# Eight turns of backward and forward planning for the instruction order of an 8-core decoder step

### What does this kernel compute?

```python
def _trunk(x, p, lru_h_past, lru_conv_past, ffn_conv_past, weights):
    ...
    h = x
    for i in range(DEPTH):                       # DEPTH = 2, D_MODEL = 1024, D_FF = 3072
        xn = rmsnorm(h, norm_mix[i])
        if i % N_MIXERS == 0:
            y, h_last, tail = lru_mixer(xn, ...)  # in-projection, causal conv, gates, scan, out-projection
            ...
        else:
            y, v = gmlp_mixer(xn, ...)
            ...
        h = h + y
        y, tail = conv_ffn(rmsnorm(h, norm_ffn[i]), ffn_conv_past[i], ffn_w_up[i],
                           ffn_conv_w[i], ffn_conv_b[i], ffn_w_down[i])
        ffn_conv_new.append(tail)
        h = h + y
        gate = jax.nn.sigmoid(rmsnorm(h, norm_ple[i]) @ ple_w_gate[i])
        h = h + gate * (p[i] @ ple_w_proj[i])
    out = rmsnorm(h, norm_final)
    ...

def conv_ffn(xn, past, w_up, conv_w, conv_b, w_down):
    up = xn @ w_up                                    # (B,T,2*D_FF)
    g, u = jnp.split(up, 2, axis=-1)
    gc, tail = causal_dwconv(g, past, conv_w, conv_b)
    return (jax.nn.gelu(gc) * u) @ w_down, tail
```

### What was edited?

`order` becomes a loop of up to eight turns. A forward turn is the old list scheduler. After it, a backward pass schedules the same nodes from the end, on the same engines, latest first, with the forward turn's end times as priorities, and the start that it finds for a node becomes its due time in the next forward turn. This holds for matmul groups too, whose due times were the recorded order before. Of all forward turns the one with the earliest planned end is emitted. The forward turn can also hand out PSUM banks, to buffers of a new class `PBuf`; the kernel still allots its banks by `Banks`, out of plain `Buf` objects. Costs, recorded operations and dependences are as before.

```diff
+class PBuf(Buf):
+    __slots__ = ("users", "bank", "left", "nodes")
+
+    def __init__(self):
+        Buf.__init__(self, "ps")
+        self.users = []
+        self.bank = None
+        self.left = 0
+        self.nodes = None
...
+NBANKS = 8
+TURNS = 8
...
+        for b in {id(b): b for b in list(reads) + list(writes)}.values():
+            if isinstance(b, PBuf):
+                if not b.users:
+                    self.pbufs.append(b)
+                b.users.append(op)
...
+        for b in self.pbufs:
+            b.nodes = list({of[x.seq].seq: of[x.seq] for x in b.users}.values())
+            b.nodes[0].opens.append(b)
+            for nd in b.nodes:
+                nd.uses.append(b)
+        best = None
+        out = None
+        rest = 0
+        for turn in range(TURNS):
+            try_out, end, held = self.forward(nodes)
+            if best is None or end < best[0] - 0.01:
+                best = (end, try_out, held, [(nd, nd.start, nd.end) for nd in nodes])
+                rest = 0
+            else:
+                rest += 1
+            print("turn", turn, round(end, 2))
+            if turn + 1 < TURNS:
+                self.backward(nodes)
+        end, out, held, times = best
+        for nd, nd.start, nd.end in times:
+            pass
+        for b, bank, before in held:
+            b.bank = bank
+            if before is not None:
+                b.users[0].preds = b.users[0].preds + [x for x in before.users if x.eng != "pe"]
+        self.out = out
+        print("nominal end", end)
+        for e in ENGS:
+            lst = []
+            for nd in out[e]:
+                lst.extend(nd.ops)
+            for i, op in enumerate(lst):
+                op.pos = i
+            self.ops[e] = lst
+
+    def forward(self, nodes):
         for nd in nodes:
             nd.left = len(nd.preds)
+            nd.ready = 0.0
...
+            bf = min(banks)
+            t = None
+            e = None
+            for en in ENGS:
+                lst = avail[en]
+                if lst:
+                    if en == "pe":
+                        r = min([max(x.ready, bf) if x.opens else x.ready for x in lst])
+                    else:
+                        r = min([x.ready for x in lst])
+                    if free[en] > r:
+                        r = free[en]
+                    if t is None or r < t:
+                        t = r
+                        e = en
+            assert t < 1e8, "no bank"
             pick = None
+            lim = t + 1e-6
             for x in avail[e]:
-                if x.ready <= t + 1e-6:
+                if x.ready <= lim and (bf <= lim or not x.opens):
                     k = x.due
-                    if e == "act" and x.table is not None and tables[0] is not None and not (x.table & tables[0]):
+                    if e == "act" and x.table is not None and tables is not None and not (x.table & tables):
                         k += TABLE_SLACK
-                    k = (k, x.seq)
-                    if pick is None or k < pick[0]:
+                    if pick is None or k < pick[0] or k == pick[0] and x.seq < pick[1].seq:
                         pick = (k, x)
             x = pick[1]
...
+            for b in x.opens:
+                k = banks.index(min(banks))
+                b.bank = k
+                held.append((b, k, last[k]))
+                last[k] = b
+                banks[k] = 1e9
+            for b in x.uses:
+                b.left -= 1
+                if b.left == 0:
+                    banks[b.bank] = max([nd.end + (0.0 if nd.eng == "pe" else HOP) for nd in b.nodes])
...
+        return out, max(free.values()), held
+
+    def backward(self, nodes):
+        T = max(nd.end for nd in nodes)
+        for nd in nodes:
+            nd.left = len(nd.succs)
+            nd.bound = T
+        avail = {e: [] for e in ENGS}
+        free = {e: T for e in ENGS}
+        tables = None
+        bus = T
+        for nd in nodes:
+            if nd.left == 0:
+                avail[nd.eng].append(nd)
+        todo = len(nodes)
+        while todo:
+            t = None
+            e = None
+            for en in ENGS:
+                lst = avail[en]
+                if lst:
+                    r = max([x.bound for x in lst])
+                    if free[en] < r:
+                        r = free[en]
+                    if t is None or r > t:
+                        t = r
+                        e = en
+            pick = None
+            lim = t - 1e-6
+            for x in avail[e]:
+                if x.bound >= lim:
+                    k = x.end
+                    if e == "act" and x.table is not None and tables is not None and not (x.table & tables):
+                        k -= TABLE_SLACK
+                    if pick is None or k > pick[0] or k == pick[0] and x.seq > pick[1].seq:
+                        pick = (k, x)
+            x = pick[1]
+            avail[e].remove(x)
+            dur = x.dur
+            if e == "act" and x.table is not None:
+                if tables is not None and (x.table & tables):
+                    tables = x.table & tables
+                else:
+                    tables = x.table
+                    dur += TABLE_COST
+            start = t - dur
+            free[e] = start
+            x.due = start
+            todo -= 1
+            for (q, at) in x.preds.values():
+                if at < 0:
+                    bb = start
+                elif q.eng == e and not q.ops[0].is_dma:
+                    bb = start + at
+                else:
+                    bb = start + at - HOP - (PE_TAIL if q.eng == "pe" else 0.0)
+                if q.ops[0].is_dma and at >= 0:
+                    bb -= q.lat * 0.75 + 2.0
+                if bb < q.bound:
+                    q.bound = bb
+                q.left -= 1
+                if q.left == 0:
+                    avail[q.eng].append(q)
```

More of the change, by code:

```diff
@@ L48 @@
 class Node:
-    __slots__ = ("eng", "seq", "ops", "preds", "succs", "dur", "lat", "table", "due", "left", "ready", "end")
+    __slots__ = ("eng", "seq", "ops", "preds", "succs", "dur", "lat", "table", "due", "left", "ready", "end",
+                 "start", "opens", "uses", "bound")
     def __init__(self, eng, seq):
@@ L64, in __init__ @@
         self.end = 0.0
+        self.start = 0.0
+        self.opens = []
+        self.uses = []
+        self.bound = 0.0
 HOP = 0.12
@@ L81, in __init__ @@
         self.ngroup = 0
+        self.pbufs = []
     def add(self, eng, fn, reads=(), writes=(), dma=False, key=None, cost=0.1, table=None, lat=0.0, order=()):
@@ L168, in order @@
                     q.due = min(q.due, nd.due + max(at, 0.0) - q.dur - q.lat - (HOP if at >= 0 else 0.0))
+        for b in self.pbufs:
[33 more added lines that the diff above has]
+    def forward(self, nodes):
         for nd in nodes:
             nd.left = len(nd.preds)
+            nd.ready = 0.0
+        for b in self.pbufs:
+            b.left = len(b.nodes)
+            b.bank = None
         avail = {e: [] for e in ENGS}
         free = {e: 0.0 for e in ENGS}
-        tables = [None]
+        tables = None
         bus = 0.0
+        banks = [0.0] * NBANKS
+        last = [None] * NBANKS
+        held = []
         out = {e: [] for e in ENGS}
@@ L201, in order @@
             if e == "act" and x.table is not None:
-                if tables[0] is not None and (x.table & tables[0]):
-                    tables[0] = x.table & tables[0]
+                if tables is not None and (x.table & tables):
+                    tables = x.table & tables
                 else:
-                    tables[0] = x.table
+                    tables = x.table
                     dur += TABLE_COST
-            start = t
-            free[e] = start + dur
+            free[e] = t + dur
+            x.start = t
             if x.ops[0].is_dma:
-                bus = max(bus, start + 1.5) + x.lat * 0.75
+                bus = max(bus, t + 1.5) + x.lat * 0.75
                 end = bus + 0.5
             else:
-                end = start + dur + (PE_TAIL if e == "pe" else 0.0)
+                end = t + dur + (PE_TAIL if e == "pe" else 0.0)
             x.end = end
@@ L216, in order @@
             todo -= 1
+            for b in x.opens:
[8 more added lines that the diff above has]
+                    banks[b.bank] = max([nd.end + (0.0 if nd.eng == "pe" else HOP) for nd in b.nodes])
+            dma = x.ops[0].is_dma
             for (s, at) in x.succs:
                 if at < 0:
-                    rr = start + dur
-                elif s.eng == e and not x.ops[0].is_dma:
+                    rr = t + dur
+                elif s.eng == e and not dma:
                     rr = end - (PE_TAIL if e == "pe" else 0.0)
```

### What did one profiled run look like?

The page is one execution under the profiler, slowest core; times in us unless marked ns, Lnnn a source line. Parts: engine busy times, 40 slices in busy tenths (PEclk is TensorE's granted clock), DMA queues, the critical chain, the costliest instruction groups (busy, mean ns, idle before and its releaser), DMA issues.

```text
span 1716.6 us, 35680 instructions; the slowest of 8 cores (1709.9 to 1716.6 us)
## 1 busy us (share of the span) xinstructions
PE 1645.4 (96%) x10895; PEld 1051.8 (61%) x10895; DVE 1258.0 (73%) x2646; ACT 945.9 (55%) x1901; POOL 578.6 (34%) x1054
## 2 busy tenths in 40 slices
PE   5899999989999999999999999899999999999996
PEld 3566666556666666666555556566666666666654
DVE  4776696977777676777757777887776767777786
ACT  4877779644434444456655443874444444555756
POOL 1144454322111111136774443822111111254543
PEclk9999999999999999999999999999999999999998
DMA  8710040074221212120076000134340404001112
GB/s 163 174 51 2 2 80 1 4 143 73 36 40 28 47 30 46 19 45 1 11 135 112 1 1 4 33 56 87 59 75 1 74 1 75 2 5 39 39 49 102
DMA packets 24218, 83.49 MB, mean 49 GB/s; under 512 B 1888, under 2 KB 15520, under 8 KB 18272
## 3 DMA queue, kind: packets, MB, share of 16 engines
q0 software_dynamic: 9712, 59.16, 20.1%
q1 hardware_dynamic: 13344, 20.84, 3.6%
q10 hardware_dynamic: 976, 1.21, 0.2%
HBM read 130.33 MB, written 10.03 MB: 82 GB/s over the span
## 4 chain that ended last, share of the span: by engine, by line
PE 82%; DVE 5%; ACT 4%; issue 4%; DMA 3%; POOL 2%; DVEq 0%; ACTq 0%; POOLq 0%; SPq 0%
PE PS L583 82%; DVE SB L567 3%; ACT SB L531 2%; POOL SB L542 1%; ACT L531 1%; DVE SB L542 1%; DMA SB<-xT 1%; DMA SB<-st_fc 1%; DMA SB<-lru_w_x 1%; ACT SB L572 0%; ACT PS L531 0%; DMA SB<-lru_w_x_in 0%; DVE SB L574 0%; POOL SB L574 0%; DVEq L293 0%
## 5 line engine op out<-in xcount | busy, mean ns | idle before, releaser
L583 PE MATMUL PS<-SB 128*128 128x352 bf16 (+7 forms) x10895 | 1645.4, 313 | 63.3 <-ACT SB L531 26.9
L583 PEld LDWEIGHTS PS<-SB 128*128 128x128 bf16 x10895 | 1051.8, 98 | 656.7 <-issue 103.3
L567 DVE SCALAR_TENSOR_TENSOR SB<-SB 128x352 f32<-128x352 f32 (+2 forms) x700 | 389.9, 576 | 223.2 <-ACT SB L572 194.6
L542 DVE TENSOR_TENSOR SB<-SB,PS 128x352 f32<-128x352 f32 (+3 forms) x968 | 462.6, 512 | 57.0 <-PE PS L583 39.3
L542 POOL TENSOR_TENSOR SB<-SB 128x352 f32<-128x352 f32 (+9 forms) x422 | 380.2, 914 | 314.6 <-DVE SB L567 120.6
L531 ACT ACTIVATE SB<-SB 128x352 f32<-128x352 f32 (+5 forms) x670 | 321.4, 505 | 232.3 <-DVE SB L567 139.8
L531 ACT ACTIVATE SB<-PS,SB 128x352 f32<-128x352 f32 (+1 forms) x432 | 256.9, 614 | 342.4 <-PE PS L583 326.9
L574 POOL COPY SB<-SB 128x2 f32<-128x2 f32 (+2 forms) x456 | 142.1, 317 | 633.7 <-ACT SB L572 469.6
L567 DVE SCALAR_TENSOR_TENSOR SB<-SB,PS 128x352 bf16<-128x352 f32 (+6 forms) x448 | 223.3, 548 | 92.1 <-ACT PS L531 50.3
L531 ACT ACTIVATE SB<-PS 128x352 f32<-128x352 f32 (+8 forms) x234 | 107.7, 472 | 116.0 <-PE PS L583 87.3
L572 ACT ACTIVATE SB<-PS 128x352 f32<-128x352 f32 (+2 forms) x376 | 152.8, 420 | 23.5 <-PE PS L583 8.6
(11 more groups left out here) (28 smaller groups left out, 73.0 us busy)
## 6 DMA issues: line engine op xcount, KB each, us to landing
SB<-ffn_w_up POOLq DMA_DIRECT2D x24, 1024.0 KB, 11.5
SB<-ffn_w_down POOLq DMA_DIRECT2D x12, 1024.0 KB, 9.7
SB<-xT SPq DMA_DIRECT2D x10, 704.0 KB, 9.4
yT<-SB SPq DMA_DIRECT2D x10, 704.0 KB, 3.3
SB<-ple_w_gate POOLq DMA_DIRECT2D x2, 2048.0 KB, 18.5
SB<-gm_w_in POOLq DMA_DIRECT2D x2, 2048.0 KB, 21.1
SB<-lru_w_x_in POOLq DMA_DIRECT2D x4, 512.0 KB, 10.2
SB<-lru_w_g_in POOLq DMA_DIRECT2D x2, 1024.0 KB, 20.1
```

What stands on the lines that cost most here:

```text
L542: emit(eng, lambda e: e.tensor_tensor(out=out.ap, in0=a.ap, in1=b.ap, op=op), R=[a, b], W=[out], cost=c)
L567: emit("dve", lambda e: e.scalar_tensor_tensor(out=out.ap, in0=a.ap, scalar=sa, in1=b.ap, op0=op0, op1=op1), R=rr, W=[out], cost=c)
L583: emit("pe", lambda e: e.matmul(ps.ap, lhsT=lhsT.ap, rhs=rhs.ap, start=start, stop=stop), R=[lhsT, rhs], W=[ps], cost=max(0.05, 0.000427 * ...
```

### What were the times without the change?

| what | value |
|---|---|
| timed executions | 1719.86, 2009.15 and 1987.65 us |
| fastest of them | 1719.86 us |
| span of the slowest core in the profiled execution | 1716.6 us |
| spans of the 8 cores there | 1709.9 to 1716.6 us |
| granted clock of TensorE, mean by core | 0.992 to 0.995 |
| busy shares: TensorE, VectorE, ScalarE, GpSimd | 96%, 73%, 55%, 34% |
| chain of work that ended last, by engine | TensorE 82%, VectorE 5%, ScalarE 4%, issue 4%, DMA 3%, GpSimd 2% |

### Faster or slower?

The kernel now needs 1.0% less time.

The changed kernel takes 1702.29 us against 1721.71 us for the kernel before (medians of all five executions of each). Executions in which one die ran at a lower granted clock, such as the 2009.15 and 1987.65 us of the table ahead and one of 1994.61 us of the changed kernel (0.82 to 0.83 on four of its cores), are left out of every comparison that follows. Of the others, four of the changed kernel took 1699.17 to 1702.49 us and three of the kernel before 1718.49 to 1721.71 us; the ratio is 0.9896, with a 95% interval of 0.9884 to 0.9909, or 17.9 us less of 1720 us. The span of the profiled execution fell from 1716.6 to 1700.7 us.

A forecast was written before the change was run, and what follows sets the result against it. The prediction took TensorE to bound the kernel almost everywhere, busy for 1645.4 of 1716.6 us. From the execution of 1719.9 us it took 19 us of waits and added 7 us given back: 1708 us, range 1688 to 1730 us.

The forecast's parts named there:

- the allowance: Whole kernel: a third of the 57.2 us of waits removed, 19 us, and 7 us given back.
- No work is added or removed, TensorE bounds it, and only its 71.2 idle us can be won.: Whole kernel: only each engine's order changes; TensorE, busy 1645.4 of 1716.6 us, leaves 71.2 us of idle time to win.
- so the matmul time stays: Whole kernel: with the same work in another order, TensorE's busy time of 1645.4 us was to stay.
- Order moves little at both ends.: First 40 us and from 1680 us on: order moves little of TensorE's 16.8 and 15.2 us of idle time.
- A third of the 57.2 us of waits for ScalarE and VectorE goes, 19 us, and 7 us come back as new stalls.: TensorE's waits, both ends included: 19 us removed; 7 us given back where instructions take longer than their tabled costs.
- The four waits: TensorE's waits for ScalarE and VectorE over the whole kernel: 26.9 + 13.9 + 8.5 + 7.9 = 57.2 us.
- Due times that count the load of ScalarE and VectorE bring forward the evictions and norms.: On ScalarE and VectorE: earlier evictions and norms should shorten TensorE's 57.2 us of waits, by 19 us.
- The rival: In gapless stretches: late dues lose recorded order's lead, doubling 57.2 us of waits, 1777 us; chance 0.09 for over 2% slower.

### Why was the prediction right, and where its terms were not?

The prediction was 1708 us, with a gain of 12 us; the gain was 17.9 us (ratio 0.9896, interval 0.9884 to 0.9909). That it came so near is in part luck: the allowance that made it was not measured, and the largest cause that can be named was not in it. The main cause is that TensorE stands still less, because orders that were planned together give it work where it used to wait: in the profiled executions its idle time fell from 71.2 to 59.2 us, and its busy time from 1645.4 to 1641.5 us. The gain falls into two parts of different kinds.

- **A stall behind one load, 6.4 us (interval 4.5 to 8.4).** The kernel before, in the same orders but with layer 0's feed-forward state left out of the computation, so that nothing waits for its load, took 1712.4 us, a ratio of 0.9963. The same edit in the changed kernel gave 0.9894 against its 0.9896: there little of the stall is left. TensorE stood 0.87 to 2.91 us at that place on the 8 cores, and not 2.64 to 4.09.
- **Orders that fit each other, 11.9 us (8 to 15, an estimate from the two intervals).** That is what is left between the two kernels without this wait. It needs both halves. New due times for all engines but TensorE gave 3.4 us in all, though TensorE no longer stood behind the load there, so beyond the stall they gave nothing (0.998 against the 0.9963 of the kernel before without the wait); for TensorE alone they gave nothing (1.0005), and, with the stall taken out, only 1 us more than the stall was worth.
- **In time.** With the new due times up to the middle of layer 0's feed-forward alone, the kernel took 1712.76 us, a ratio of 0.9949, so 8.8 us belong to that early stage, the stall among them, and some 9 us come after it.

Point by point:

- **"No work is added or removed, TensorE bounds it, and only its 71.2 idle us can be won."** The first held: 10,895 matmuls in both, and 370 to 600 us stayed gapless. The last step, "so the matmul time stays", failed: it fell by 3.9 us. In the early stall, with TensorE idle for 4.09 us, its granted clock was 0.75 between 360 and 370 us, and 1.00 with the wait taken away. On the slowest core TensorE was busy at half clock for 18.9 us before and for 13.3 us in the changed kernel, which is worth some 2.8 of the 3.9 us (an estimate: half of the difference). The stall alone is not the reason: with the wait taken out of the kernel before, the slowest core was busy for 1646.2 us and not 1645.4, for it then ran at half clock elsewhere (6.8 us from 870 us on).
- **"Order moves little at both ends."** Held at the start: 23.17 and 23.83 us busy in the first 40. At the end, the last 184 us of matmul work lost 26.4 us where they had lost 29.2.
- **"A third of the 57.2 us of waits for ScalarE and VectorE goes, 19 us, and 7 us come back as new stalls."** The four waits fell to 44.9 us, by 12.3; the whole idle time fell by 12.0. That the net sum was right to a tenth of a us is luck: a third and 7 us were allowances, and neither part was measured. What was missing from the 17.9 us are the 3.9 us of matmul time, and 2 us by which the timed ratio differs from the two profiled spans.
- **"Due times that count the load of ScalarE and VectorE bring forward the evictions and norms."** This step failed. In the early stage that gained, the norm of the feed-forward's second tile was put back, from 1528 started matmuls to 1605, and the first scan of the recurrence's last tile from 1627 to 1664. Counted in the same way over the whole kernel, 35 of the 4,444 operations of VectorE and ScalarE (on the slowest cores, without loads of activation tables) come forward by more than 34 matmuls (5 us) and 77 go back by as much. And as the cause it was only half. With exactly these due times for all engines but TensorE, and TensorE's old ones, the gain was 3.4 us.
- **A wait read by its name.** 4.1 us of the waits that were summed as evictions on ScalarE were not ScalarE's: it stood for GpSimd, and GpSimd for a load that took 18.45 us. The chain of waits before had that piece, its longest DMA piece, and the prediction did not use it. This stall, 6.4 us, was the largest part of the gain that has one cause.
- **The rival**, by which late due times take away TensorE's lead, double its waits and cost 1777 us, did not come: the waits fell. But the danger it named is real. With only TensorE's due times new, TensorE stood 7.49 us behind the same load, which then took 20.5 us, and the planned gain was lost.

What stays open: the 11.9 us are located by stage and by engine, but not by single instructions. Putting back the norm and the scan goes with the 4.3 us won from 225 to 300 us of work (9.1 us lost before, 4.8 changed), but it is not enough to win them: with new due times for TensorE alone the two came as late (after 1614 and 1656 started matmuls), and that stage lost 10.2 us. It was not tried whether another turn of the planning, with a like planned end, would gain as much.

### What carries over to other kernels?

When orders are planned from a cost model, plan all engines' due times from one schedule and emit them together: here each half alone was worth 0 to 3.4 us and the whole 17.9. Don't rank plans by their planned ends when these differ by a few us; run them. And before counting a wait as an engine's, follow it to what that engine itself waited for: a small load behind large weight loads can be the cause, two engines away.

### What was not expected of the hardware?

The 384 KB state load took 18.45 us when issued right behind 3 MB of weights on another queue, 20.5 us in one other order, and 4.41 us when issued 17 us later near the end of them; so issuing it 17 us later cost only 3.2 us of landing (on the slowest cores; 13 us and 0.7 us in the median of the 8). And the order of planned ends says little about the order of times: the plans that ended at 1693.8, 1696.7, 1699.5, 1702.3 and 1703.7 us took 1719.11, 1702.29, 1712.76, about 1720 and 1714.83 us.
